# The 16-key remainder of an attention block, weighed in one matmul of 64 rows

## The diff under test

The probabilities of the 16 remaining keys are copied four times beside each other by GpSimd (`rest`, 64 columns) and transposed as 64 rows. ScalarE copies all 64 rows as high parts into `pt_hi`; VectorE then turns rows 32 to 63 into low parts, in place. Four small DMAs per block stack the keys' parts as high, low, high, low (`ck_rest`, 64 rows). One matmul of 64 rows so sums high by high, low by high, high by low, and also low by low, which the three matmuls left out.

```diff
+            def load_rest(b):
+                if b:
+                    sp.wait_ge(masked, LOGITS_TO[2 * b - 1])
+                    sp.wait_ge(rest_load, REST_LOAD_0 + 64 * b)
+                else:
+                    sp.wait_ge(mixs_store, MIXS_0 + 16 * KD)
+                for n, part in enumerate((ck_hi, ck_lo, ck_hi, ck_lo)):
+                    sp.dma_start(ck_rest[b][META * n:META * n + META, :].bitcast(F32), part[0:META, b + 1, :].bitcast(F32)).then_inc(rest_load, 16)
...
             def turn(g, r):
...
+                if r == blk + 1:
+                    pe.wait_ge(rest_done, REST_DONE_0 + g + 1)
                 for h in range(4):
-                    mm = pe.transpose(ps[0:k, n % 2, P * h:P * h + P], logit[:, g % 2, h, P * r:P * r + k], ident[:, :])
+                    if r == blk + 1:
+                        mm = pe.transpose(ps[0:REST, n % 2, P * h:P * h + P], rest[:, h].rearrange("p n k -> p (n k)"), ident[:, :])
+                    else:
+                        mm = pe.transpose(ps[:, n % 2, P * h:P * h + P], logit[:, g % 2, h, P * r:P * r + P], ident[:, :])
...
             def weigh(g, r):
...
+                if r == blk + 1:
+                    pe.wait_ge(rest_load, REST_LOAD_0 + 64 * (blk + 1))
+                    pe.matmul(ps[:, 3, :], ck_rest[blk][:, :], pt_hi[0:REST, n % 3, :], start=False, stop=True).then_inc(pv_step, 1)
+                    return
...
             def low_part(g, r):
...
+                if r == GROUPS[g][0] + 1:
+                    low = pt_hi[REST // 2:REST, n % 3, :]
+                    dve.tensor_tensor(low, ps[REST // 2:REST, n % 2, :], low, ALU.subtract).then_inc(ptlo_done, 1)
+                    return
...
+            def last_keys(g):
+                a = block_keys(GROUPS[g][0]) - META
+                pool.wait_ge(norm_done, 3 * (g + 1))
+                pool.wait_ge(pnorm_done, PNORM_0 + g + 1)
+                if g:
+                    pool.wait_ge(trans_full, CHUNKS_TO[g - 1])
+                pool.tensor_copy(rest[:, :, :, :], logit[:, g % 2, :, a:a + META].unsqueeze(2).broadcast_to([P, 4, 4, META])).then_inc(rest_done, 1)
...
             for g, (blk, hg) in enumerate(GROUPS):
                 if g in BEFORE:
                     behind(BEFORE[g])
                 if g == 9:
                     behind(AROUND[8])
                 if g in AROUND and g not in (8, 9):
                     behind(AROUND[g])
+                last_keys(g)
                 if g == 9:
                     for c in range(KD):
                         attended(c)
                 if g + 1 < len(GROUPS):
                     probabilities(g + 1)
```

More of the change, by code:

```diff
@@ L324, in build @@
         q_lo = place("q_lo", [P, 2, HEADS, P], F32R, ST + 12 * S)
+        REST = 4 * META
+        ck_rest = [place(f"ck_rest{b}", [REST, P], F32R, W_RAW + 6 * KD * P * 4 + 4 * SC_AT[b - 1] if b else RB + 28 * S) for b in range(NB)]
+        rest = place("rest", [P, 4, 4, META], F32, ST + 28 * S)
         o_f = place("o_f", [P, KD, BANK], F32, RB)
@@ L528, in build @@
         x2g_done, X2G_0 = wsp_done, 1
-        hs1_store, HS1_0 = xts_store, 16 * KD
+        rest_load, REST_LOAD_0 = xts_store, 16 * KD
+        rest_done, REST_DONE_0 = pool_step, 18
+        hs1_store, HS1_0 = xts_store, REST_LOAD_0 + 64 * NB
         h_load, H_LOAD_0 = xres_load, 64
@@ L796, in load_residual @@
                 sp.dma_start(xtr[:, n % 4, :], xt_scratch[m][:, META + BANK * h:META + BANK * h + BANK]).then_inc(xt_load[n % 4], 16)
+            def load_rest(b):
[6 more added lines that the diff above has]
+                    sp.dma_start(ck_rest[b][META * n:META * n + META, :].bitcast(F32), part[0:META, b + 1, :].bitcast(F32)).then_inc(rest_load, 16)
+            REST_AT = {("g1", 4): 0, ("g1", 6): 1, ("g1", 7): 2, ("wb0", 1): 3, ("wb0", 2): 4, ("wb0", 3): 5, ("wb0", 5): 6, ("wb0", 7): 7}
             QUERIES_AT = {("g1", 4): 1, ("g1", 5): 2, ("g1", 6): 3, ("g1", 7): 4, ("wb0", 1): 5, ("wb0", 2): 6}
@@ L827, in _ @@
                     load_queries(QUERIES_AT[key])
+                if key in REST_AT:
+                    load_rest(REST_AT[key])
                 if key == ("wb0", 3):
@@ L1200, in turn @@
                 n = (CHUNKS_TO[g - 1] if g else 0) + r
-                k = META if r == blk + 1 else P
                 if n >= 2:
                     pe.wait_ge(ptlo_done, n - 1)
+                if r == blk + 1:
+                    pe.wait_ge(rest_done, REST_DONE_0 + g + 1)
                 for h in range(4):
-                    mm = pe.transpose(ps[0:k, n % 2, P * h:P * h + P], logit[:, g % 2, h, P * r:P * r + k], ident[:, :])
+                    if r == blk + 1:
+                        mm = pe.transpose(ps[0:REST, n % 2, P * h:P * h + P], rest[:, h].rearrange("p n k -> p (n k)"), ident[:, :])
+                    else:
+                        mm = pe.transpose(ps[:, n % 2, P * h:P * h + P], logit[:, g % 2, h, P * r:P * r + P], ident[:, :])
                 mm.then_inc(trans_full, 1)
@@ L1218, in weigh @@
                 for i, (a, r_) in enumerate(((ck_hi, pt_hi), (ck_hi, pt_lo), (ck_lo, pt_hi))):
-                    mm = pe.matmul(ps[:, 3, :], a[0:k, r, :], r_[0:k, n % 3, :],
-                                   start=r == 0 and i == 0, stop=r == blk + 1 and i == 2)
+                    mm = pe.matmul(ps[:, 3, :], a[:, r, :], r_[:, n % 3, :], start=r == 0 and i == 0, stop=False)
                 mm.then_inc(pv_step, 1)
@@ L1882, in high_part @@
                 n = (CHUNKS_TO[g - 1] if g else 0) + r
-                k = META if r == GROUPS[g][0] + 1 else P
+                k = REST if r == GROUPS[g][0] + 1 else P
                 act.wait_ge(trans_full, n + 1)
@@ L2521, in low_part @@
                 n = (CHUNKS_TO[g - 1] if g else 0) + r
-                k = META if r == GROUPS[g][0] + 1 else P
                 dve.wait_ge(pthi_done, n + 1)
-                dve.tensor_tensor(pt_lo[0:k, n % 3, :], ps[0:k, n % 2, :], pt_hi[0:k, n % 3, :], ALU.subtract).then_inc(ptlo_done, 1)
+                if r == GROUPS[g][0] + 1:
+                    low = pt_hi[REST // 2:REST, n % 3, :]
+                    dve.tensor_tensor(low, ps[REST // 2:REST, n % 2, :], low, ALU.subtract).then_inc(ptlo_done, 1)
+                    return
+                dve.tensor_tensor(pt_lo[:, n % 3, :], ps[:, n % 2, :], pt_hi[:, n % 3, :], ALU.subtract).then_inc(ptlo_done, 1)
             def branch_gated(h, m):
```

## The program it belongs to

```python
c_sel = jax.vmap(lambda cb, ib: cb[ib])(c, sel)
logits = jnp.einsum('bqhd,bqkd->bqhk', qb, c_sel).astype(jnp.float32) * ATTN_SCALE
valid = (sel <= pb[None, :, None])[:, :, None, :]
p = jax.nn.softmax(jnp.where(valid, logits, -jnp.inf), axis=-1).astype(c.dtype)
return jnp.einsum('bqhk,bqkd->bqhd', p, c_sel)
```

## The kernel as it stood

| | |
|---|---|
| median of three runs | 2229.39 us (2228.0 to 2237.49) |
| profiled execution, span | 2227.9 us |
| TensorE matmuls busy | 2163.1 us, 97% |
| VectorE busy | 1419.8 us, 64% |
| GpSimd busy | 1053.2 us, 47% |
| ScalarE busy | 917.5 us, 41% |
| TensorE's share of the chain that ended last | 82% |

### Profiler output for the unedited kernel

How to read it: one execution, slowest core, us unless ns; L and a number is a source line. 1 busy time by engine, 2 the same in 40 slices (tenths; PEclk the granted TensorE clock), 3 DMA queues, 4 the chain that set the end, 5 groups by cost and what they waited for, 6 DMA issues and landing times.

```text
span 2227.9 us, 30033 instructions
## 1 busy us (share of the span) xinstructions
PE 2163.1 (97%) x10752; PEld 1782.5 (80%) x10752; DVE 1419.8 (64%) x2791; ACT 917.5 (41%) x1628; POOL 1053.2 (47%) x759
## 2 busy tenths in 40 slices
PE   7999999999999999999989999999999999999998
PEld 6986788998887777877767878788888878888986
DVE  5278799999942466743687665666457746206934
ACT  6244522233225674533443232333445554227733
POOL 1365433455554344236736555555588723132173
PEclk9999999999999999999999999999999999999999
DMA  3311211211233222135525444455866321111131
GB/s 116 131 58 63 67 48 48 57 39 43 69 103 118 66 64 83 39 114 180 180 81 179 134 150 152 147 180 179 309 231 207 115 105 57 48 47 34 47 120 76
DMA packets 243831, 238.48 MB, mean 107 GB/s; under 512 B 10337, under 2 KB 186110, under 8 KB 243694
## 3 DMA queue, kind: packets, MB, share of 16 engines
q1 hardware_dynamic: 239536, 223.49, 30.9%
q10 hardware_dynamic: 4158, 13.16, 1.5%
HBM read 174.54 MB, written 61.15 MB: 106 GB/s over the span
## 4 chain that ended last, share of the span: by engine, by line
PE 82%; DVE 9%; POOL 3%; issue 2%; ACT 2%; DMA 1%; SPq 0%; ACTq 0%; DVEq 0%; POOLq 0%
PE ps L996 29%; PE ps L1301 16%; PE ps L1329 9%; PE ps L1375 9%; PE ps L1187 6%; PE ps L1596 3%; PE ps L1162 2%; PE ps L1219 2%; PE ps L1205 1%; DVE score L2449 1%; PE ps L1574 1%; PE ps L1056 1%; POOL w_lo L3159 1%; PE ps L1094 1%; POOL wo_lo L3490 1%
## 5 line engine op out<-in xcount | busy, mean ns | idle before, releaser
L3159 POOL TENSOR_TENSOR w_lo<-w_raw,w_hi 128x256 fp32r<-128x256 f32 (+2 forms) x241 | 301.0, 1270 | 589.1 <-ACT w_hi L1625 589.1
L996 PE MATMUL ps<-x_hi,w_hi 128*128 128x512 f32 (+2 forms) x960 | 360.8, 376 | 0.4 <-ACT mix_s L1766 0.4
L996 PE MATMUL ps<-x_lo,w_hi 128*128 128x512 f32 (+2 forms) x960 | 358.4, 373 | 0.0
L996 PE MATMUL ps<-x_hi,w_lo 128*128 128x512 f32 (+2 forms) x960 | 356.5, 371 | 0.0
L996 PEld LDWEIGHTS ps<-x_hi,w_hi 128*128 128x128 f32 x960 | 180.3, 188 | 37.0 <-issue 4.8
L996 PEld LDWEIGHTS ps<-x_hi,w_lo 128*128 128x128 f32 x960 | 180.6, 188 | 28.7
L996 PEld LDWEIGHTS ps<-x_lo,w_hi 128*128 128x128 f32 x960 | 180.2, 188 | 28.6 <-issue 0.2
L2480 DVE MATCH_REPLACE8 score<-best,score 128x400 f32<-128x400 f32 (+3 forms) x224 | 184.6, 825 | 0.0
L2476 DVE MAX8 best<-score 128x8 f32<-128x400 f32 (+3 forms) x224 | 180.8, 839 | 1.4
L1625 ACT CAST w_hi<-w_raw 128x1024 fp32r<-128x1024 f32 (+1 forms) x129 | 127.8, 990 | 104.0 <-PE ps L996 65.6
L1301 PE MATMUL ps<-x_hi,wr_hi 128*128 128x512 f32 x352 | 139.9, 397 | 4.4 <-DVE x_lo L2638 2.0
(11 more groups left out here) (474 smaller groups left out, 5391.3 us busy)
## 6 DMA issues: line engine op xcount, KB each, us to landing
w_raw<-in_w_in SPq DMA_DIRECT2D x74, 512.0 KB, 3.6
wdr<-as_scratch SPq DMA_DIRECT2D x77, 256.0 KB, 3.7
rawg<-in_w_gate_up SPq DMA_DIRECT2D x22, 512.0 KB, 3.9
rawu<-in_w_gate_up SPq DMA_DIRECT2D x22, 512.0 KB, 5.3
wdr<-in_w_down SPq DMA_DIRECT2D x22, 512.0 KB, 6.4
as_scratch<-ac SPq DMA_DIRECT2D x44, 256.0 KB, 3.7
wt_scratch<-wdr SPq DMA_DIRECT2D x33, 256.0 KB, 4.8
as_scratch<-a SPq DMA_DIRECT2D x33, 256.0 KB, 3.7
```

The costliest lines, as they stand in the source:

```text
L996: mm = pe.matmul(ps[:, b, 0:n], w[:, s, P * k:P * k + P], r[:, k, t0:t0 + n], start=k == 0 and i == 0, stop=k == kd - 1 and i == 2 and ext ...
L3159: low = pool.tensor_tensor(w_lo[:, p % 2, a:a + step], w_raw[:, p % 2, a:a + step], w_hi[:, p % 2, a:a + step], ALU.subtract)
```

## A guess before measuring

TensorE was taken to set the pace from about 682 to 976 us. Added 16.5 us less 7.0 us saved gave net 9.5, plus about 1.5 for slower matmuls after gaps: 2241 us, range 2235 to 2247.

## Timing with the edit

Change in run time: +0.76%.

| | before | after |
|---|---|---|
| median | 2229.39 us, 5 runs (2228.0 to 2237.49) | 2245.93 us, 5 runs (2242.96 to 2253.49) |
| ratio after to before | | 1.0076, 95% interval 1.0063 to 1.0088 |
| profiled execution, span | 2227.9 us | 2242.2 us |
| TensorE matmuls busy | 2163.1 us | 2161.0 us |
| VectorE busy | 1419.8 us | 1427.5 us |

A forecast was written before the change was run, and what follows sets the result against it.

The forecast's parts named there:

- The main cause: Attention steps, 682 to 976 us: TensorE turns the remainder only after GpSimd's copies, behind a weight panel's low part; 16.5 us added.
- The copy: On GpSimd, the remainder's four copies count as one piece of 0.7 us, 0.8 us with its signal.
- The waits: TensorE waits 6.2, 4.9, 3, 1.6 us in steps one, two, five, seven; GpSimd's chain 0.8 in the tenth; sum 16.5.
- The loads of the stacked keys: Loads of the stacked keys for the remainder's matmul land long before use; no time added.
- The clock: TensorE's matmuls after two new gaps of 5 to 6 us run slower, costing 1 to 2 us.
- The saving: TensorE, remainder's matmuls: two fewer per step, 0.47 us, in fifteen of 16 steps (the tenth hides it); 7.0 us.
- Its subtraction: VectorE's subtraction for the remainder's low part keeps its length; no time added.
- The way to the other side: First two steps: GpSimd reaches its copy before the turn, panel's split not ahead; about 2225 us; chance of faster 0.04.

## Afterwards

### Why the prediction was right, and where it was off

The forecast was 2241 us, 2235 to 2247, slower by over 0.5% with a chance of 0.50; measured were 2245.93 us, slower by 0.63 to 0.88%. The terms of the forecast, 9.5 us of waits less the saving and 1.5 us for the clock, make 2240.4 us on top of 2229.39, not quite the 2241 given. It left nearly as much chance, 0.46, to a change within 0.5%, so the direction was held to be little better than even.

**The main cause is the one forecast.** TensorE may transpose the remaining keys only when GpSimd has copied them, and GpSimd, which works through its list in order, has the low part of a weight panel ahead of the copy, for which it must itself wait until ScalarE has made the high part. The copy lasts 0.4 us; TensorE waited for it four times, 15.0 us in all. With the copy moved ahead of the panel in every step and nothing else altered, the kernel took 2227.21 us, and 1.3 us of these waits were left. With the copy and the wait alone put into the kernel before, it took 2247.79 us against 2228.89, with the same 15.0 us. The Trainium skill, page "PSUM — Partial Sum Buffer", section "Engine vs sequencer instructions", states that the queues of ScalarE, VectorE and GpSimd are strictly first in, first out. The trace agrees: GpSimd stood idle 4.64 us ahead of the first panel, with a copy behind it in the list whose input was ready: moved ahead of the panel, the copy ran at 687.25 us, right behind the split of the queries and without a wait. What the forecast left unsaid is that ScalarE's high part was held up by TensorE itself: ScalarE idled 4.54 us until TensorE's dense run ended, so TensorE stood through a chain of work that it had itself released only then.

**The waits were sized well.** Forecast were 6.2, 4.9, 3 and 1.6 us in the first, second, fifth and seventh step and 0.8 us more on GpSimd's own chain of work in the tenth, 16.5 in all. Measured were 5.80, 4.55, 3.33, 1.31 and, from the panel's start to the end of the attended values' split, 0.4, so 15.4 in all. The copy, at 0.4 us, was half of what was put. The loads of the stacked keys were forecast to land in time, and none of TensorE's waits in this stage ends with one.

**The clock was put too low.** Forecast were 1 to 2 us, by the pattern of one slow run of 24 matmuls (7.49 us) in the kernel before. After the first two waits the granted clock was 0.80 and 0.87 over the next 8 and 7 us, where it was 1.00 before; 24 matmuls took 6.94 and 6.63 us instead of 5.58, and the four transposes ahead of them 0.7 us from their first start to the next work, where after the shorter third wait they took 0.35. Together 3.1 us. The Trainium skill, page "TensorE: Matmul & The Clock Gate", section "What's actually happening", describes a gate that gives half the clock after idleness and the whole after activity; the trace agrees, with matmuls of 512 columns starting 0.43 us apart after the first wait and then 0.23. Beside these, one dense run ahead of all waits ran at 0.72 in the profiled execution (1.00 before) and cost 1.55 us. It follows an idle stretch of 1.8 us that the kernel before has too. The profiled executions of three more kernels, with the copy early in every step, with the copy and the wait alone, and with the copy early in the first two steps, show 0.91, 0.61 and 0.73 there; whether the change has a part in it isn't settled.

**The saving was put too high; this is the term that was mis-sized most.** It was taken as two matmuls in each of fifteen steps, 0.47 us each, 7.0 us, on the ground that TensorE sets the pace everywhere but in the tenth. The size of one was nearly right: in the first step of the kernel before the three matmuls went from 696.38 to the next work at 697.26, 0.88 us, and in the kernel after the one goes from 706.27 to 706.70, 0.43. But with the copy early in every step, where hardly a wait hides it, TensorE's dense runs came earlier, against the kernel before, by 0.12 to 0.49 us in each of thirteen steps, 4.7 us in all, and later by 0.58 and 0.14 in the eleventh and twelfth: 4.0 us of 7.0. In these two steps VectorE sets the pace: the next dense run waits for VectorE to take a product out of PSUM (`gy_s`), and the next turns wait for its division of the probabilities. TensorE's waits in the kernel after, 878 to 930 us:

```profile
PE ps L1205 <- DVE gy_s L2559: 1.3, 2, 1.0
PE ps L1237 <- DVE pt_hi L2549: 1.0, 1, 1.0
PE ps L1227 <- DVE logit L2542: 0.9, 1, 0.9
```

Ahead of the dense run (first line) TensorE idled 0.3 us before, once, and ahead of the turns (third line) 0.6; the time freed on TensorE went into these two. The second line is TensorE waiting for the remainder's low part ahead of the one matmul, as it did before (0.9).

VectorE also became later. Its subtraction was forecast to keep its length, and does, 0.68 us; but the instruction behind it starts 0.72 us after the subtraction's start, where it was 0.60. VectorE's timelines in the twelfth step, first the kernel before, then the kernel after:

```profile
884.86 0.68 DVE L2524 TENSOR_TENSOR pt_lo<-ps,pt_hi 16x512 fp32r<-16x512 f32 x1 [0.29 <-ACT pt_hi L1887]
885.46 0.67 DVE L2532 TENSOR_TENSOR gy_s<-ps,g1h 128x512 f32<-128x512 f32 x1
```

```profile
902.90 0.68 DVE L2549 TENSOR_TENSOR pt_hi<-ps,pt_hi 32x512 fp32r<-32x512 f32 x1 [0.29 <-ACT pt_hi L1911]
903.62 0.69 DVE L2559 TENSOR_TENSOR gy_s<-ps,g1h 128x512 f32<-128x512 f32 x1
```

In the kernel that has the copy and the wait but not the new subtraction it is 0.60, and the eleventh and twelfth steps there take as long as before. Which part of the new form costs the 0.12 us (in place, 32 rows, rows 32 to 63) wasn't tried. In the third step, too, TensorE's wait for VectorE ahead of the logits grew, from 0.57 to 0.72 us with the copy early.

The medians put the saving lower still. The kernel with the copy and the wait alone, which has the waits without the saving, took 1.9 us more than the kernel after, and the kernel with the copy early 1.7 us less than the kernel before, with 1.3 us of waits left. That speaks for 2 to 3 us rather than 4, but runs of one kernel lie up to 10 us apart, so it isn't settled.

**The sum.** In the profiled execution of the kernel after, the dense run ahead of the first turns starts 0.56 us later than before and the last dense run of the attention 16.66 us later, so 16.1 us were lost in between: 15.0 of waits, 3.1 of clock behind them, 1.55 of the early dense run, 0.4 in the tenth step, less the 4.0 saved with the copy early, which makes 16.05. The forecast of 9.5 net of waits and saving should have been 11.4, and its 1.5 for the clock 3.1 or more. That the stage's 16.1 us is so near the 16.5 in the medians is partly luck: over the whole span the same profiled execution is only 14.3 us longer.

**The way to the other side** was that the panel's split might not stand ahead of the copy in the first two steps, with about 2225 us. The reading of GpSimd's list that ruled it out was right. The time was too low: without the first two waits the forecast's own terms leave 16.5 less 11.1 of waits and 7.0 of saving, 2227.8 us, and with the copy put ahead of the split in those two steps the kernel took 2235.54 us, since 5.7 us of waits stayed, the third was followed by the lower clock, and the saving was smaller. With the copy ahead in every step it took 2227.21 us.

### What to carry to other kernels

A new operation on an engine that is half idle costs what stands ahead of it in that engine's list, and what that waits for in turn, not its own length: 0.4 us of work cost 15.0 us of TensorE's time. Before placing one, read from the timeline when its input is ready and when its reader wants it, and put it ahead of work that waits for something later. Follow that chain to its end: here it led back to the waiting engine itself. A saving on the pacing engine counts only in steps where nothing else sets the next start, and a gap opened in that engine can be paid for again in the clock of the work behind it.

### What the runs showed of the hardware

- Rows of a matmul's operand don't set its time here: the middle one of three with 16 rows was followed 0.23 us later by the next, as one of 128 rows between equals is. The first and the last of the three took 0.33 and 0.32, the single one of 64 rows 0.43, so by these starts, as an estimate, about 0.1 us goes with each change of rows beside it.
- VectorE divides 784 probabilities three times ahead of the twelfth step's turns. In the kernel before, the first division took 0.63 us, with GpSimd idle for most of it, and the other two 0.99 and 0.92, with GpSimd splitting queries beside them. In the kernel after, all three ran beside that splitting and took 1.01, 0.91 and 0.90 us. The first of them in VectorE's timeline of the kernel after:

```profile
885.32 1.01 DVE L2542 TENSOR_SCALAR logit<-logit,inv_sum 128x784 f32<-128x784 f32 x1
```

And GpSimd's:

```profile
885.16 3.78 POOL L3302 TENSOR_TENSOR q_lo<-q_f,q_hi 128x256 fp32r<-128x256 f32 x4 [3.10 <-ACT q_hi L1870]
```

Such work of GpSimd takes 2.8 us elsewhere and took 3.47 here in the kernel before, so both engines lost, and a little more after the change. That this meeting, with the later start of VectorE's work, cost the eleventh step its saving is read from the traces, and wasn't tried by itself.

- GpSimd copied 256 elements of each partition, read from 64, in 0.40 us, where its subtraction of 256 took 0.70.
